# ScalarE's order in the seven-product FFN: the copy of the running sum ahead of a cast

## The chip, the cores and the metric

The kernel runs on one core of one Trainium2 chip. The metric is the device time of one execution in microseconds; the median of several runs counts. A separate execution was recorded by the hardware profiler, and all rows below come from it.

## The reference, cut to what matters

A diffusion step over 640 tokens (512 latent, 128 context), width 1024, four layers. Layers 0 and 3 mix tokens by attention, layer 1 by a recurrent scan, layer 2 by pooling. Each mixer is followed by a dense gated FFN with 2816 hidden columns:

```python
def swiglu(h, wg, wu, wd):
    return (jax.nn.silu(h @ wg) * (h @ wu)) @ wd
...
        fp = swiglu(modulate(yp, mp[3], mp[4]), ffn_wg[layer], ffn_wu[layer], ffn_wd[layer])
        yp = layer_norm(ALPHA * yp + mp[5] * fp, ln_g[layer, 1], ln_b[layer, 1])
```

The shifts, scales and gates of each layer come from a product of the condition with a 1024 x 6144 matrix.

## The kernel before

The kernel is written by hand: every engine has its own instruction list in program order, and semaphores couple the lists. What an engine does next is thus fixed by the order in which its list is written, and an instruction that waits holds up all behind it on its engine.

In layers 1 to 3 the FFN's products `h @ wg` and `h @ wu` are done by a scheme of seven block products for eight (Strassen's, in Winograd's form). Two hidden column tiles of 128 of one of the factors make a **set** (the first two tiles are done by ordinary products); sets with an even number give the gate (`wg`), sets with an odd number the other factor (`wu`), so sets 2p and 2p + 1 belong together. A layer has twenty sets in three **groups**, beginning at sets 0, 6 and 14. After the sets of a group come its eight **down blocks** with `wd`. The hidden columns and token halves are cut into quarters; a set has seven **products** 0 to 6, each of four 128-row tiles in three passes (weights and data are both split into a high and a low part, and high x high, low x high and high x low are added): 12 matmuls of 320 columns.

A product needs an **operand**: a 128 x 512 weight as high part `w_hi` and low part `w_lo`. ScalarE casts the high part (`high`, L2824), then the low part is subtracted off: for products 0, 1 and 5, whose operand is a raw weight (`w_raw`, `g_raw`), and for the down blocks by GpSimd (L1197), for products 2, 3, 4 and 6, whose operand is a sum of raw weights, by VectorE (`sum_low`, L3246). The sums are made by VectorE in PSUM (`weight_sums`, L3234, L3235, L3237, L3239), for the next set and at the beginning of a set's work. The operands stand in a ring of eight places. So the place of product j is filled, when it has been used, with the operand eight further on in the order: behind product 1 comes the operand of product 2 of the next set, a sum.

Products 0, 2, 4 and 5 of a set add up in one PSUM bank, the **running sum** (bank 4 in even sets, 7 in odd ones). Behind 0, 2 and 4 ScalarE copies it out (`corner_copied`, L2859, into `g_G` or `g_U`), and PE must not add the next product before that copy is done. VectorE adds the products of the other two banks to the copies: product 1 (L3297), product 3 (L3308), product 6 (L3320). Product 6 goes into the bank of product 3, so PE waits with it for L3308. PE's order in a set s is products 1, 2, 3, 4 of s, 0 of s + 1, 5 and 6 of s.

In an even set that doesn't open a group, the pair of sets before is finished: VectorE's last multiplication (L3323) makes `g_U`, ScalarE casts it in two instructions (`pair_activated`, L2839, `g_ahi`), VectorE subtracts the low part (L3212). In layers 1 and 2 VectorE also multiplies up the modulation of the next layer (`half_step`, L3262), in pieces that lie between L3246 and L3308 in most sets; layer 3 has none.

ScalarE's order in a set is written out in `seven`, with `after(j)` for the cast that the place of product j takes: before the change the cast behind product 1 (`after(1)`) stood ahead of `pair_activated` and of the copy behind product 2. That cast waits for the fourth sum of the next set:

```python
                    if j in SUM_ORDER and type(n) is not tuple:
                        act.wait_ge(s7.sum, at.sum + 4 * n + SUM_READ[j])
                        weight, width = ps[:, SUM_BANK[j], :], QUARTER
```

SP's queue loads the raw weights, and waits for the low parts and the sums that read the place before.

Of the kernel before, what the change touches and what calls it, by code (L numbers as in the profile page):

```python
# [269 lines left out]
def down_operand(g, c):  # L270

    return OPERAND_AT[("down", g, c), 0]
# [101 lines left out]
def build(nc, a, o):  # L374
    ctx = ExitStack()
    with ctx:
# [1797 lines left out]
        def _(act):  # L2174
# [619 lines left out]
            def seven(L):  # L2794
# [13 lines left out]
                def high(o):  # L2808

                    if o >= len(OPERANDS):  # L2810
                        return
                    if o < RING:
                        act.wait_ge(q.mm, q.at.mm + 1 + o // RS)
                    else:
                        act.wait_ge(s7.prod, at.prod + o - RING + 1)
                    n, j = OPERANDS[o]
# [3 lines that stand above are left out]
                    else:  # L2820
                        act.wait_ge(*seven_land(L, raw_chunk(o)))
                        weight, width = seven_weight(L, o)
                    s, c = weight_slot(L, o)
                    nc.scalar.copy(whi[:, s, c:c + width], weight).then_inc(s7.hi, 1)  # L2824
# [23 lines left out]
                def corner_copied(s, j):  # L2848


                    gated, o = s % 2 == 0, OPERAND_AT[s, j]
                    if not gated and j == 0:
                        act.wait_ge(q.lo, q.at.lo + 2 + s // 2 * 2)
                    elif s == 0:
                        act.wait_ge(q.act, q.at.act + (2 if j else 1))
                    elif gated:
                        act.wait_ge(s7.act, at.act + 4 * (s // 2 - 1) + (4 if j else 1))
                    act.wait_ge(s7.prod, at.prod + o + 1)
                    nc.scalar.copy((m.G if gated else m.U)[:, {0: 0, 2: 1, 4: 3}[j], :], ps[:, 4 if gated else 7, 0:HT]).then_inc(s7.copied, 1)  # L2859
# [21 lines left out]
                for g in range(GROUPS):  # L2881
                    for s in range(GROUP_SETS[g], GROUP_SETS[g + 1]):
                        opening, gated, more = s == GROUP_SETS[g], s % 2 == 0, s + 1 < GROUP_SETS[g + 1]
                        after = lambda j, n=s: high(OPERAND_AT[n, j] + RING)
                        if opening:
                            corner_copied(s, 0)
                            after(0)
                        if not gated:
                            act.wait_ge(s7.post, at.post + 3 * s)
                            af(m.G[:, 0:2, :], m.G[:, 0:2, :], ACT.Silu).then_inc(s7.silu, 1)  # L2890
                        after(1)
                        if gated and not opening:
                            pair_activated(s // 2 - 1)
                        corner_copied(s, 2)
                        after(2)
                        after(3)
                        corner_copied(s, 4)
                        after(4)
                        if more:
                            corner_copied(s + 1, 0)  # L2900
                            after(0, s + 1)
                        if gated:
                            act.wait_ge(s7.prod, at.prod + OPERAND_AT[s, 5] + 1)
                            af(m.G[:, 2, :], ps[:, 4, 0:HT], ACT.Silu, scale=-1.0).then_inc(s7.silu, 1)
                            act.wait_ge(s7.post, at.post + 3 * s + 2)
                            af(m.G[:, 3, :], m.G[:, 3, :], ACT.Silu, scale=-1.0).then_inc(s7.silu, 1)
                        after(5)
                        after(6)
                        for n in HALVES_OF[s]:
                            load_half(n + 2)  # L2910
                        if s < 4:
                            for kt in range(2 * s, 2 * s + 2):
                                af(x[:, kt, :], x[:, kt, :], ACT.Identity, bias=lna[:, 0, 1, kt:kt + 1],
                                   scale=lna[:, 0, 0, kt:kt + 1]).then_inc(q.xa, 1)
                    pair_activated(s // 2)
                    for c in range(KD):
                        o, now = down_operand(g, c), list(HALVES_OF[g, c])
                        high(o + RING)
                        for n in now[:-1]:
                            load_half(n + 2)  # L2920
                        high(o + 1 + RING)
                        for n in now[-1:]:
                            load_half(n + 2)
# [1192 lines left out]
```

## Time and profile before

| | |
|---|---|
| median of 3 runs | 3746.22 us (3743.66 to 3746.88) |
| profiled execution | 3750.71 us, span of its instructions 3748.9 us |
| mean granted TensorE clock | 0.961 of full speed |
| busy: PE, VectorE, ScalarE, GpSimd | 3336.6, 2713.0, 1319.7, 1625.5 us |
| seven-product sets and down blocks | layer 1 from 1774 to 2202, layer 2 from 2376 to 2796, layer 3 from 3287 to 3676 us |

The profile calls TensorE PE (its matmuls; PEld are its weight loads), VectorE DVE, ScalarE ACT and GpSimd POOL. L2859 is line 2859 of the kernel. A row of a timeline gives start and duration, and in brackets how long the engine had been idle and what released it. A row of the windows gives the stretch and its length, the busy time and number of instructions of PE, PEld, DVE, ACT and POOL, the granted clock (1.00 is full speed), the DMA share and GB/s. Times are counted from the span's start.

### The profile page before, as it was taken

To read this page: it belongs to the slowest core of one execution; us is meant where nothing else is said; L and a number is where in the kernel's file an instruction comes from. 1 tells how busy PE (TensorE), PEld (TensorE's weight loads), DVE (VectorE), ACT (ScalarE), POOL (GpSimd) and SP (SyncE) were. 2 spreads that over 40 slices of the span, in tenths; PEclk is the share of its full clock that TensorE was granted. 3 is DMA by queue.
4 is the path that set the end of the run, shared out by engine and by line. 5 is a ranking of instruction groups with operands and counts; after the bars stand their busy time and mean duration, and the time that the engine had idled before them with its cause. 6 is when DMAs were issued, how large, how long until landed. Compare 5 with 4: busy or idle time off the path is not lost.

```text
span 3748.9 us, 73200 instructions
## 1 busy us (share of the span) xinstructions
PE 3336.6 (89%) x30180; PEld 3122.8 (83%) x30180; DVE 2713.0 (72%) x4062; ACT 1319.7 (35%) x2682; POOL 1625.5 (43%) x1291
## 2 busy tenths in 40 slices
PE   7888999999799688889898994899998999989997
PEld 6677899999788688888898983898987777989997
DVE  6666788686862676648898999898988555664556
ACT  4333220001453355433523233524243333352432
POOL 4575466565456456444323232332333222443321
PEclk9999999999899799999999997999999999999999
DMA  7110234452255444221343421243432000222221
GB/s 249 54 60 24 79 130 152 135 164 85 102 188 167 101 100 102 64 96 56 120 145 110 144 94 39 81 155 110 150 112 72 29 18 18 63 75 74 89 65 54
DMA packets 236857, 367.67 MB, mean 98 GB/s; under 512 B 107056, under 2 KB 116464, under 8 KB 236400
## 3 DMA queue, kind: packets, MB, share of 16 engines
q1 hardware_dynamic: 178512, 250.83, 22.2%
q10 hardware_dynamic: 58016, 112.18, 9.0%
q8 instruction: 240, 3.93, 0.4%
q14 instruction: 89, 0.73, 0.1%
HBM read 326.41 MB, written 36.54 MB: 97 GB/s over the span
## 4 chain that ended last, share of the span: by engine, by line
PE 53%; DVE 31%; issue 6%; ACT 5%; DMA 2%; SPq 1%; POOL 0%; ACTq 0%; DVEq 0%; POOLq 0%
PE ps L1270 22%; PE ps L1487 10%; PE ps L1552 6%; DVE g_acc L3262 5%; PE ps L1699 3%; PE ps L1712 2%; PE ps L1730 2%; DVE w_lo L3246 2%; DVE ps L3235 1%; DVE x L3026 1%; DVE ps L3234 1%; DVE x L3115 1%; PE ps L1671 1%; DVE m_mx L3450 1%; PE ps L1339 1%
## 5 line engine op out<-in xcount | busy, mean ns | idle before, releaser
L1197 POOL TENSOR_TENSOR w_lo<-w_raw,w_hi 128x512 fp32r<-128x512 f32 (+1 forms) x258 | 362.1, 1406 | 715.7 <-ACT w_hi L2824 714.8
L1025 POOL TENSOR_SCALAR w_hi<-w_raw 128x1024 fp32r<-128x1024 f32 x168 | 195.8, 1165 | 596.2 <-PE ps L1270 329.0
L1487 PE MATMUL ps<-g_quarters,w_hi 128*128 128x320 f32 x1440 | 355.9, 322 | 56.3 <-DVE g_G L3308 16.8
L1487 PE MATMUL ps<-g_thi,w_hi 128*128 128x320 f32 x960 | 306.6, 319 | 51.2 <-ACT g_G L2859 45.3
L3262 DVE SCALAR_TENSOR_TENSOR g_acc<-g_half,silu_c,g_acc 128x512 f32<-128x512 f32 x336 | 310.4, 965 | 5.8 <-DMA g_half<-in_ada_w 1.8
L1487 PEld LDWEIGHTS ps<-g_quarters,w_hi 128*128 128x128 f32 x1440 | 259.4, 198 | 64.5 <-DVE g_G L3308 19.7
L1487 PE MATMUL ps<-g_tlo,w_hi 128*128 128x320 f32 x960 | 301.4, 314 | 0.0
L1487 PE MATMUL ps<-g_thi,w_lo 128*128 128x320 f32 x960 | 301.2, 314 | 0.0
L3026 DVE SCALAR_TENSOR_TENSOR x<-ps,mod,x 128x320 f32<-128x320 f32 x336 | 126.9, 434 | 182.3 <-PE ps L1552 93.4
L1030 POOL TENSOR_TENSOR w_lo<-w_raw,w_hi 128x512 fp32r<-128x512 f32 x168 | 256.7, 1528 | 0.0
L2824 ACT CAST w_hi<-w_raw 128x512 fp32r<-128x512 f32 (+1 forms) x258 | 155.7, 607 | 271.9 <-PE ps L1552 192.1
L1028 POOL TENSOR_TENSOR w_lo<-w_raw,w_hi 128x512 fp32r<-128x512 f32 x168 | 243.1, 1447 | 14.1
L1552 PE MATMUL ps<-g_ahi,w_hi 128*128 128x320 f32 x1056 | 242.3, 311 | 0.0
L1552 PE MATMUL ps<-g_ahi,w_lo 128*128 128x320 f32 x1056 | 241.1, 310 | 0.0
L1552 PE MATMUL ps<-g_alo,w_hi 128*128 128x320 f32 x1056 | 241.1, 310 | 0.0
L1487 PEld LDWEIGHTS ps<-g_thi,w_hi 128*128 128x128 f32 x960 | 184.1, 192 | 64.8 <-ACT g_G L2859 51.6
L2824 ACT CAST w_hi<-ps 128x512 fp32r<-128x512 f32 x240 | 136.7, 593 | 272.5 <-DVE ps L3239 200.7
L1487 PE MATMUL ps<-g_quarters,w_lo 128*128 128x320 f32 x720 | 230.2, 320 | 0.0
L2999 DVE SCALAR_TENSOR_TENSOR f_acc<-f_unit,silu_c,f_acc 128x512 f32<-128x512 f32 x196 | 225.4, 1190 | 3.1
L3246 DVE TENSOR_TENSOR w_lo<-ps,w_hi 128x512 fp32r<-128x512 f32 x240 | 161.7, 685 | 59.9 <-ACT w_hi L2824 57.9
L1487 PEld LDWEIGHTS ps<-g_tlo,w_hi 128*128 128x128 f32 x960 | 184.4, 192 | 0.0
L1487 PEld LDWEIGHTS ps<-g_thi,w_lo 128*128 128x128 f32 x960 | 184.3, 192 | 0.0
(507 smaller groups left out, 9548.6 us busy)
## 6 DMA issues: line engine op xcount, KB each, us to landing
w_raw<-in_w SPq DMA_DIRECT2D x256, 512.0 KB, 3.6
g_half<-in_ada_w ACTq DMA_DIRECT2D x96, 512.0 KB, 4.0
f_unit<-in_ada_w ACTq DMA_DIRECT2D x28, 1024.0 KB, 5.7
w_raw<-in_w SPq DMA_DIRECT2D x64, 256.0 KB, 2.9
g_raw<-in_w SPq DMA_DIRECT2D x30, 512.0 KB, 3.6
up_scratch<-r_o ACTq DMA_DIRECT2D x40, 320.0 KB, 2.5
ada_ring<-in_ada_w SPq DMA_DIRECT2D x8, 1024.0 KB, 6.6
late_step<-in_ada_w SPq DMA_DIRECT2D x32, 256.0 KB, 3.5
```

The costliest lines, as they stand in the source:

```text
L1025: nc.gpsimd.tensor_scalar(whi[:, slot, :], raw[:, raw_slot, :], 1.0, 0.0, ALU.mult, ALU.add).then_inc(w_hi_done, 1)
L1028: nc.gpsimd.tensor_tensor(wlo[:, slot, 0:half], raw[:, raw_slot, 0:half], whi[:, slot, 0:half].bitcast(F32), ALU.subtract)
L1030: nc.gpsimd.tensor_tensor(wlo[:, slot, half:], raw[:, raw_slot, half:], whi[:, slot, half:].bitcast(F32), ALU.subtract).then_inc(w_split, 1)
L1197: nc.gpsimd.tensor_tensor(wlo[:, s, c:c + width], weight, whi[:, s, c:c + width].bitcast(F32), ALU.subtract).then_inc(q.plo, 1)
L1270: last = mm(ps[:, 2 * b + h, 0:HT], w, half(r, h), start=kt == 0 and n < 2, stop=kt == KT - 1 and n >= 4)
L1487: last = mm(ps[:, bank, 0:HT], wt, r, start=first and k == 0 and n == 0, stop=k == 3 and n == 2, skip_group_check=not first)
L1552: last = mm(ps[:, 2 * b + h, 0:HT], wt, r[:, k, h * HT:(h + 1) * HT], start=n == 0 and i < 2, stop=n == tiles - 1 and i >= 4)
L2824: nc.scalar.copy(whi[:, s, c:c + width], weight).then_inc(s7.hi, 1)
L2999: last = stt(acc[:, cd, :], unit[:, k, :], by, acc[:, cd, :], ALU.mult, ALU.add)
L3026: last = stt(xs, ps[:, 2 * b + h, t0:t1], gate[:, c, cd:cd + 1], xs, ALU.mult, ALU.add)
L3246: tt(wlo[:, w, c:c + QUARTER], ps[:, SUM_BANK[j], :], whi[:, w, c:c + QUARTER].bitcast(F32), ALU.subtract).then_inc(s7.dlo, 1)
L3262: last = stt(acc[:, cd, :], unit, by, acc[:, cd, :], ALU.mult, ALU.add)
```

## The change

One line moves: `after(1)` goes from ahead of `pair_activated` and the copy behind product 2 to behind them. Nothing else is changed.

```diff
@@ -2888,10 +2888,10 @@
                         if not gated:
                             act.wait_ge(s7.post, at.post + 3 * s)
                             af(m.G[:, 0:2, :], m.G[:, 0:2, :], ACT.Silu).then_inc(s7.silu, 1)
-                        after(1)
                         if gated and not opening:
                             pair_activated(s // 2 - 1)
                         corner_copied(s, 2)
+                        after(1)
                         after(2)
                         after(3)
                         corner_copied(s, 4)
```

ScalarE's order in set 2 of layer 1, an even set that doesn't open a group, from the one order to the other (`w_hi<-ps` are casts of sums, `g_ahi` the pair's casts, `g_G<-ps` copies of the running sum; L2913 scales the residual, in the first four sets of a layer only):

```order
 L2835 DMA g_half<-in_ada_w 128x2x512
 L2913 ACTIVATE x<-x,lna 128x640 x2
-L2824 CAST w_hi<-ps 128x512
-L2839 CAST g_ahi<-g_U 128x640 x2
-L2859 COPY g_G<-ps 128x320
-L2824 CAST w_hi<-ps 128x512 x2
+L2839 CAST g_ahi<-g_U 128x640 x2
+L2859 COPY g_G<-ps 128x320
+L2824 CAST w_hi<-ps 128x512 x3
 L2859 COPY g_G<-ps 128x320
 L2824 CAST w_hi<-w_raw 128x512
```

The cast for product 2 of set 3 has moved behind the two casts of the pair and the copy behind product 2, and stands with the casts for products 3 and 4.

In set 1 of layer 1, an odd set, there is no pair to cast:

```order
 L2890 ACTIVATE g_G<-g_G 128x640
-L2824 CAST w_hi<-ps 128x512
-L2859 COPY g_U<-ps 128x320
-L2824 CAST w_hi<-ps 128x512 x2
+L2859 COPY g_U<-ps 128x320
+L2824 CAST w_hi<-ps 128x512 x3
 L2859 COPY g_U<-ps 128x320
 L2824 CAST w_hi<-w_raw 128x512
```

There the cast has moved behind the copy alone. In the last set of a group the operand eight further on is a raw weight of the group's second down block, and that cast moves behind the copy. The lists of PE, VectorE, GpSimd and SP are the same in both kernels.

## Rows read from the trace of the kernel before

**Rows 1.** The chain that ended last, shares of the span by engine.
```profile
PE 53%; DVE 31%; issue 6%; ACT 5%; DMA 2%; SPq 1%; POOL 0%; ACTq 0%; DVEq 0%; POOLq 0%
```

**Rows 2.** Windows of layer 3's sets 6, 8, 9, 5 and layer 2's 10, 8, 0.
```profile
3435.96:3448.28 12.32, 12.32 (x87) 12.32 (x86) 5.89 (x11) 6.19 (x13) 4.08 (x3) 1.00 0.16 43
3460.96:3475.27 14.31, 12.59 (x87) 12.32 (x85) 9.10 (x14) 6.92 (x14) 4.08 (x3) 1.00 0.25 75
3475.27:3487.94 12.67, 12.58 (x86) 12.32 (x85) 9.38 (x15) 5.73 (x11) 4.62 (x3) 1.00 0.29 83
3366.54:3377.88 11.34, 10.82 (x75) 10.56 (x74) 2.94 (x6) 5.01 (x9) 9.01 (x7) 1.00 0.37 104
2587.77:2604.28 16.51, 12.85 (x86) 12.32 (x85) 14.22 (x18) 7.03 (x14) 4.48 (x3) 1.00 0.40 128
2559.04:2575.12 16.08, 14.13 (x87) 13.87 (x85) 13.51 (x21) 6.92 (x14) 4.29 (x3) 0.89 0.29 96
2383.00:2401.20 18.20, 15.54 (x84) 15.22 (x85) 10.74 (x14) 8.60 (x18) 7.44 (x5) 0.83 0.36 116
```

**Rows 3.** PE's waits in layers 1, 2, 3: total us, times, longest.
```profile
PE ps L1487 <- ACT g_G L2859: 14.9, 8, 2.2
...
PE ps L1487 <- ACT g_G L2859: 15.6, 8, 2.7
...
PE ps L1487 <- ACT g_G L2859: 14.7, 8, 2.7
```

**Rows 4.** Timeline of PE, layer 3, set 8: the start of product 4.
```profile
3468.13 0.41 PE L1487 MATMUL ps<-g_thi,w_hi 128*128 128x320 f32 x1 [1.72 <-ACT g_G L2859]
```

**Rows 5.** Timeline of ScalarE in the same set.
```profile
3465.91 0.58 ACT L2824 CAST w_hi<-ps 128x512 fp32r<-128x512 f32 x1 [4.13 <-DVE ps L3239]
3466.39 1.35 ACT L2839 CAST g_ahi<-g_U 128x640 fp32r<-128x640 f32 x2
3467.65 0.43 ACT L2859 COPY g_G<-ps 128x320 f32<-128x320 f32 x1
```

**Rows 6.** Timeline of VectorE in the same set.
```profile
3461.68 0.49 DVE L3323 TENSOR_TENSOR g_U<-g_U,g_G 128x320 f32<-128x320 f32 x1
...
3465.13 0.70 DVE L3239 TENSOR_TENSOR ps<-w_raw,ps 128x512 f32<-128x512 f32 x1
...
3470.70 0.49 DVE L3308 TENSOR_TENSOR g_G<-g_G,ps 128x320 f32<-128x320 f32 x1 [0.39 <-ACT g_G L2859]
```

**Rows 7.** Timeline of VectorE, layer 2, set 10.
```profile
2591.94 0.69 DVE L3239 TENSOR_TENSOR ps<-w_raw,ps 128x512 f32<-128x512 f32 x1
2593.97 1.56 DVE L3212 TENSOR_TENSOR g_alo<-g_U,g_ahi 128x640 fp32r<-128x640 f32 x2 [1.33 <-ACT g_ahi L2839]
...
2601.88 0.49 DVE L3308 TENSOR_TENSOR g_G<-g_G,ps 128x320 f32<-128x320 f32 x1
```

**Rows 8.** Timeline of PE in the same set: the start of product 6.
```profile
2602.42 0.41 PE L1487 MATMUL ps<-g_quarters,w_hi 128*128 128x320 f32 x1 [1.94 <-DVE g_G L3308]
```

**Rows 9.** Timelines of PE and ScalarE, layer 2, set 0, around product 4.
```profile
2389.58 0.31 PE L1487 MATMUL ps<-g_tlo,w_hi 128*128 128x320 f32 x1
2392.55 0.54 PE L1487 MATMUL ps<-g_thi,w_hi 128*128 128x320 f32 x1 [2.66 <-ACT g_G L2859]
...
2391.59 0.58 ACT L2824 CAST w_hi<-ps 128x512 fp32r<-128x512 f32 x1 [5.04 <-DVE ps L3239]
```

**Rows 10.** Timeline of ScalarE, layer 3, set 5: the cast behind product 1.
```profile
3368.50 0.62 ACT L2824 CAST w_hi<-w_raw 128x512 fp32r<-128x512 f32 x1 [0.50 <-PE ps L1487]
```

**Rows 11.** Timeline of PE, layer 1, set 4: matmuls at the lower clock.
```profile
1850.44 0.47 PE L1487 MATMUL ps<-g_thi,w_lo 128*128 128x320 f32 x1
1850.71 0.47 PE L1487 MATMUL ps<-g_tlo,w_hi 128*128 128x320 f32 x1
```

**Rows 12.** Timeline of ScalarE, layer 3, set 6.
```profile
3438.98 0.59 ACT L2824 CAST w_hi<-ps 128x512 fp32r<-128x512 f32 x1 [1.83 <-DVE ps L3239]
```

**Rows 13.** Timeline of VectorE, layer 3, set 9.
```profile
3479.05 0.69 DVE L3239 TENSOR_TENSOR ps<-w_raw,ps 128x512 f32<-128x512 f32 x1
```

## The prediction

> **What bounds the kernel now.** I read the chain of waits first: PE has 53% of the path and VectorE 31% [rows 1], so in some stretch PE waits for others. The windows of single sets show where. Set 6 of layer 3 opens its group and has no wait: 12.32 us, which is 84 matmuls at 0.147 us, 1.76 us for each of seven products. That is PE's floor for any set. Set 8 of the same layer takes 14.31, set 9 12.67, set 10 of layer 2 16.51 [rows 2]. The list of PE's waits says for whom: in each layer eight waits of 14.7 to 15.6 us in total end with ScalarE's copy into g_G (L2859) [rows 3]. Eight a layer are set 0 and the seven even sets that don't open a group.
>
> In the timeline of set 8, layer 3, PE starts product 4 at 3468.13 after 1.72 us of idleness [rows 4]. ScalarE explains it: the cast for set 9's sum 2 starts at 3465.91, then the pair's two casts (3466.39), then the copy (3467.65) [rows 5]. Yet product 2, which that copy reads, ended at 3460.96 + 2 x 1.76 = 3464.48, and the pair's last input (L3323) at 3462.17. ScalarE stood at the head of its queue for VectorE's fourth sum, over at 3465.83 [rows 6]. Two works that were ready, pair and copy, stood behind one that wasn't.
>
> **The change, part by part.** Nothing is added or removed; in each set the cast `after(1)` goes behind the pair's casts and the copy.
>
> *Even sets, layer 3.* Pair casts: 1.35 us from 3462.25, over by 3463.6. The copy then waits for product 2 only: 3464.48 plus 0.2 (what the later copies need behind a product), over by 3465.1. Product 3 ends at 3466.24, so product 4 follows without a gap. The moved cast is not late: the sums end at 3465.83, when ScalarE is free again; it and the two behind it end by 3467.5, before product 4 ends (3468.0) and the next copy is due. VectorE has room: in the old order L3308 ended at 3471.19 [rows 6], while product 5, ahead of the one that needs it, ended at 3460.96 + 14.31 - 1.76 = 3473.5. So the set falls to the floor: 14.31 - 12.32 = 1.99, seven times: **13.9 us**. What is late next is nothing on PE: the copy after product 4 has 0.5 us of room.
>
> *Odd sets, layer 3.* The copy ends a few tenths earlier than behind the cast: 12.67 - 12.32 = 0.35, seven times: **2.5 us**.
>
> *Even sets, layers 1 and 2.* The same wait goes, but product 6 waits for L3308, and there VectorE carries the next layer's modulation (L3262) between. In set 10 of layer 2 its sums end at 2592.63, then it idles 1.33 us for the pair's casts [rows 7]. With the pair cast early it goes on at once, and L3308 ends 1.27 us earlier (2602.37 to 2601.10; a few hundredths stay between instructions). PE starts product 6 at 2602.42 now, released by L3308 after 1.94 us of idleness [rows 8]. It would be there six products after the set's start, at 2587.77 + 10.56 = 2598.33, and wait to 2601.15, some 2.8, and the set gains VectorE's 1.27, not PE's 1.99: fourteen sets, **17.8 us**. Bounds: 0 if the gap turns the clock down (below), 1.99 if VectorE's own work shrank with it.
>
> *Odd sets, layers 1 and 2.* Mostly VectorE is last there; bounds 0 and 14 x 0.35 = 4.9; I take **1**.
>
> *Set 0 of each layer.* In layer 2 it takes 18.20 us. PE's last matmul of product 3 began at 2389.58; product 4, which could have begun 0.15 later, did at 2392.55, after the copy behind the cast [rows 9], and ran at a clock that had fallen: the window of set 0 has 0.83 [rows 2]. After the change product 4 starts at 2389.73, product 0 of set 1 ends at 2393.25; the casts behind the sums (three, 1.6 us from 2391.59) put the next copy at 2393.2 to 2393.6, so 0.4 us of wait stays; then two products, over at 2397.17 against 2401.20: 4.03, three layers: **12.1 us**. If the lower clock stayed it would be 2.7.
>
> *What is moved past.* In sets 0, 6 and 14 the casts come later by up to a copy, where PE has no need for them yet. In the last set of a group the moved cast is of a down weight: from 3368.50 [rows 10] to behind the copy that follows product 2, 2.1 us later. GpSimd's low part and SP's load of the chunk four blocks on follow it by as much. Cover: PE begins the down products when the set ends, at 3377.88 [rows 2], 7 us after the moved cast, and this weight is for their second block. Nothing; without the cover 9 x 2.1 = 19 us. GpSimd's other work hangs on casts that keep their place.
>
> Sum: 13.9 + 2.5 + 17.8 + 1 + 12.1 = 47.3 us.
>
> *The clock.* Set 8 of layer 2, with one such wait, shows a granted clock of 0.89; set 10, with two, kept 1.00 [rows 2]. At the lower of the two levels, 1.2 GHz, matmuls start 0.267 us apart (1850.44, 1850.71) [rows 11] for 0.147, so one product run wholly at it costs 12 x 0.12 = 1.44. The change takes away twenty-four gaps and lengthens the one before product 6 in up to fourteen sets. Bounds: 0 and 14 x 1.44 = 20 us; since sets like set 8 already run with a fall, I take three new ones, **4 us**. The Trainium skill, "TensorE: Matmul & The Clock Gate", section "Why this matters for your kernels", speaks against the change here: idle gaps between bursts of matmuls bring the half clock back. [...] The windows above show waits of two microseconds with a fall and without.
>
> So 43.3 us: 3750.7 - 43.3 = 3707.4 for the profiled execution. That execution lies 4.5 us over the median of the runs shown, 3746.2, against which I forecast 3746.2 - 43.3 = 3702.9, **3703 us**.
>
> **The rivals.**
> A, the forecast: 3695 to 3711 (the clock at 0 to 12, the odd sets of layers 1 and 2 at up to 4.9).
> B, *the clock eats layers 1 and 2*: each longer gap before product 6 is followed by a fall that lands on product 6, which VectorE then waits for. 1.44 x 14 = 20 lost: gain 47.3 - 20.2 = 27.1, 3719. For it: set 8's 0.89. Against: set 10's 1.00, and the falls that go with the removed gaps.
> C, *VectorE gives way*: in layers 1 and 2 its work between the sums and L3308 shrinks by 0.72 us a set, since casts and copies that ran beside it are gone from there; PE's whole 1.99 counts fourteen times, 10.1 more, and no new fall: gain 57.4, 3688.8. For it: L3308 ended 9.7 us after the sums in set 10 [rows 7]; a tenth of that would do. Against: its instructions stay as many.
> D, *slower*: ScalarE's queue now hangs on PE. The casts of three sums stand behind the copy, the copy behind product 2; if VectorE comes to its low parts first, it waits, and with it L3308, product 6 and the next set. Set 6 of layer 3 shows the size: its cast started at 3438.98 [rows 12], product 2 ends at 3439.48, so the cast behind the copy would start at 3439.48 + 0.2 + 0.43 = 3440.11, 1.13 later. In the 34 sets of layers 1 and 2 with such casts, 38.4 us, their own gain gone, against 13.9 + 2.5 + 12.1 = 28.5 elsewhere: 9.9 slower, 3756. It decides from 0.84 us a set (28.5 / 34). Against: in even sets the copy would be over 4.15 us after the start (two products, 0.2, and 0.43 of its own), the sums at 4.86; in set 9, which is odd, the sums end at 3479.74 [rows 13], 0.3 us after the copy would.
> E, *the wait only moves*: product 5 waits for the copy after product 4, now behind three casts, and takes all 2 us: 3746. Against: the casts are over 0.5 us before.
>
> **How the numbers follow.** Chances: A 0.65, B 0.15, C 0.10, D 0.04, E 0.06. The likeliest is 3703. Low end 3691 (most of C lies under it), high end 3720 (B's time, and little over it); D, E and most of C stay out, some 18%. Faster by over 0.2% (7.5 us, about what a measurement of this kernel can tell): A, B, C, 0.90. Same: E, 0.06. Slower: D, 0.04.
>
> **What would show it.** Right: PE's waits on L2859 in layers 1 to 3 fall from 45 us to under 5; even sets of layer 3 at 12.3; the gap before product 6 in layers 1 and 2 grows to 2.8, VectorE's wait before L3212 gone; set 0 at 14.2. Wrong: low clock in most even sets of layers 1 and 2 (B); VectorE's waits on L2824 grow (D); PE's waits on L2859 stay as large, at product 5 (E).

## The result, and the profile after

| | before | after |
|---|---|---|
| median | 3746.55 us (4 runs, 3743.66 to 3747.83) | 3711.36 us (4 runs, 3708.84 to 3716.17) |
| profiled execution | 3750.71 us, span 3748.9 | 3716.17 us, span 3714.3 |
| mean granted clock | 0.961 | 0.960 |

The ratio is 0.9909, 95% interval 0.9891 to 0.9926: 35.2 us faster by the medians, where 43.3 were forecast. The profiled execution is the slowest of the four; the other three took 3708.84 to 3713.5.

The chain of waits has moved as it should [rows 1]: PE has more of the path, ScalarE and VectorE less.

```profile
PE 57%; DVE 29%; issue 5%; ACT 3%; DMA 2%; SPq 1%; POOL 1%; ACTq 0%; DVEq 0%; POOLq 0%
```

The windows of sets, columns as in [rows 2]: layer 3's sets 8 and 9, then layer 2's sets 10, 8, 16, 2 and 0, then layer 3's set 0.

```profile
3437.13:3449.45 12.32, 12.32 (x87) 12.32 (x86) 8.91 (x14) 7.04 (x14) 4.08 (x3) 1.00 0.27 87
3449.45:3461.77 12.32, 12.32 (x87) 12.32 (x86) 9.29 (x15) 5.83 (x11) 4.63 (x3) 1.00 0.27 86
2575.78:2590.85 15.07, 12.58 (x87) 12.32 (x85) 14.11 (x18) 7.14 (x14) 4.25 (x3) 1.00 0.48 141
2545.36:2562.77 17.41, 13.43 (x87) 13.16 (x85) 15.78 (x21) 7.25 (x14) 4.52 (x3) 0.95 0.36 118
2725.67:2741.72 16.05, 14.10 (x87) 13.83 (x85) 13.78 (x19) 7.25 (x14) 4.51 (x3) 0.90 0.34 107
2400.21:2416.26 16.05, 13.55 (x86) 13.28 (x85) 14.13 (x18) 8.77 (x16) 4.27 (x3) 0.93 0.43 132
2373.70:2387.89 14.19, 14.01 (x85) 13.72 (x85) 10.69 (x14) 8.51 (x18) 7.40 (x5) 0.90 0.45 149
3278.80:3293.79 14.99, 14.99 (x85) 14.99 (x85) 10.70 (x14) 8.61 (x18) 7.44 (x5) 0.81 0.21 71
```

Layer 3 is at PE's floor, in even sets (14.31 before) and odd ones (12.67). In layer 2, set 10 fell from 16.51 to 15.07, but set 8 *rose* from 16.08 to 17.41, with VectorE busy for 15.78 us where it was 13.51 [rows 2]. That row is where the search for the missing microseconds begins; that the old order too can give this set more than 17.4 us is shown further down.

The list of PE's waits, in layers 1, 2 and 3 (total us, times, longest):

```profile
PE ps L1487 <- DVE g_G L3308: 18.7, 7, 4.0
...
PE ps L1487 <- ACT g_U L2859: 1.5, 3, 0.5
...
PE ps L1487 <- DVE g_G L3308: 18.7, 7, 4.0
...
PE ps L1487 <- ACT g_U L2859: 1.5, 3, 0.5
...
PE ps L1487 <- ACT g_U L2859: 1.5, 3, 0.5
```

The eight waits on `g_G` from L2859 [rows 3] are gone in all three layers. In their place PE waits before product 6 for VectorE's L3308, in all seven even sets of layers 1 and 2. Before, the same list had these rows for it, layer 1 and layer 2:

```profile
PE ps L1487 <- DVE g_G L3308: 11.5, 7, 3.3
...
PE ps L1487 <- DVE g_G L3308: 5.3, 4, 1.9
```

So three of layer 2's even sets had no such wait before. VectorE's waits in layer 2, before and then after:

```profile
DVE w_lo L3246 <- ACT w_hi L2824: 14.5, 13, 3.3
DVE g_alo L3212 <- ACT g_ahi L2839: 10.3, 9, 1.3
```

```profile
DVE w_lo L3246 <- ACT w_hi L2824: 12.6, 11, 3.0
...
DVE g_alo L3212 <- ACT g_ahi L2839: 1.0, 2, 0.7
```

The wait for the pair's casts is all but gone (10.3 us before, 1.0 after), and the moved casts are not late: the wait on L2824 fell too.

ScalarE's timeline in layer 3, set 8, which answers to [rows 5]:

```profile
3437.85 1.35 ACT L2839 CAST g_ahi<-g_U 128x640 fp32r<-128x640 f32 x2
3440.90 0.43 ACT L2859 COPY g_G<-ps 128x320 f32<-128x320 f32 x1 [1.70 <-PE ps L1487]
3442.08 1.56 ACT L2824 CAST w_hi<-ps 128x512 fp32r<-128x512 f32 x3 [0.75 <-DVE ps L3239]
```

The copy now waits for PE alone, and the three casts go off when the sums are there. VectorE's and PE's timelines in layer 2, set 10, which answer to [rows 7] and [rows 8]:

```profile
2580.55 1.55 DVE L3212 TENSOR_TENSOR g_alo<-g_U,g_ahi 128x640 fp32r<-128x640 f32 x2
...
2583.61 4.80 DVE L3262 SCALAR_TENSOR_TENSOR g_acc<-g_half,silu_c,g_acc 128x512 f32<-128x512 f32 x4
2588.45 0.49 DVE L3308 TENSOR_TENSOR g_G<-g_G,ps 128x320 f32<-128x320 f32 x1
```

```profile
2588.99 0.41 PE L1487 MATMUL ps<-g_quarters,w_hi 128*128 128x320 f32 x1 [2.49 <-DVE g_G L3308]
```

In this set, from which the forecast was drawn, all came close to what was worked out: no idleness before L3212, L3308 at 12.67 us after the set's start for 14.11 (1.44 us earlier, where 1.27 were forecast).

Where the time went, by class of set. Each entry is a sum over the sets of the class of what they shortened by; a set's length goes from its first matmul on PE's timeline to that of the next.

| | forecast | layer 1 | layer 2 | layer 3 | measured |
|---|---|---|---|---|---|
| even sets, layer 3 | 13.9 | | | 13.9 | 13.9 |
| odd sets, layer 3 | 2.5 | | | 2.5 | 2.5 |
| set 0 | 12.1 | 4.05 | 4.05 | 3.25 | 11.3 |
| odd sets, layers 1 and 2 | 1 | 1.4 | 0.3 | | 1.7 |
| even sets, layers 1 and 2 | 17.8 - 4 | 6.7 | 1.6 | | **8.3** |
| opening and last sets, down blocks | 0 | 2.1 | -0.2 | | 2.0 |
| sum (from the unrounded entries) | 43.3 | 14.3 | 5.8 | 19.7 | 39.8 |

The rest of the program, whose instructions are the same, took some 5 us longer in this execution, which makes the 34.6 us between the two spans. Over thirteen traces of kernels that issue the same instructions ahead of layer 1's sets, that part took 1770.2 to 1780.8 us, with no order in it that goes with the experiments. So comparisons of one or two per mille below are made by sets and not by medians. Sets vary too: the run with the change in the opening sets alone, described further down, has the old order in the even sets, and there the seven of layers 1 and 2 took 114.4 and 116.6 us, where the trace of before has 116.9 and 112.0. With that run in place of before, the 8.3 of the table would be 10.5.

### The profile page after: what moved, and what is told of

Its sections match the earlier page's. It is cut to its first block, busy times and chain, and to the rows that moved or that the text cites. A ratio compares the mean times of both kernels' runs of the same rounds, so it can differ in the third digit from the quotient of the medians.

```text
span 3714.3 us, 73200 instructions
## 1 busy us (share of the span) xinstructions
PE 3325.2 (90%) x30180; PEld 3122.3 (84%) x30180; DVE 2708.3 (73%) x4062; ACT 1323.3 (36%) x2682; POOL 1630.0 (44%) x1291
## 4 chain that ended last, share of the span: by engine, by line
PE 57%; DVE 29%; issue 5%; ACT 3%; DMA 2%; SPq 1%; POOL 1%; ACTq 0%; DVEq 0%; POOLq 0%
PE ps L1270 22%; PE ps L1487 13%; PE ps L1552 6%; DVE g_acc L3262 5%; PE ps L1699 3%; PE ps L1712 2%; PE ps L1730 2%; DVE x L3026 1%; DVE w_lo L3246 1%; DVE x L3115 1%; PE ps L1671 1%; DVE m_mx L3450 1%; PE ps L1339 1%; DVE x L3102 1%; DVE ps L3695 1%
## 5 line engine op out<-in xcount | busy, mean ns | idle before, releaser
L3262 DVE SCALAR_TENSOR_TENSOR g_acc<-g_half,silu_c,g_acc 128x512 f32<-128x512 f32 x336 | 309.0, 961 | 4.9 <-DMA g_half<-in_ada_w 0.8
L3026 DVE SCALAR_TENSOR_TENSOR x<-ps,mod,x 128x320 f32<-128x320 f32 x336 | 126.9, 434 | 182.1 <-PE ps L1552 94.1
L2824 ACT CAST w_hi<-w_raw 128x512 fp32r<-128x512 f32 (+1 forms) x258 | 154.8, 607 | 271.6 <-PE ps L1552 192.9
L3246 DVE TENSOR_TENSOR w_lo<-ps,w_hi 128x512 fp32r<-128x512 f32 x240 | 159.0, 685 | 56.3 <-ACT w_hi L2824 54.7
L2824 ACT CAST w_hi<-ps 128x512 fp32r<-128x512 f32 x240 | 131.7, 591 | 133.9 <-DVE ps L3239 65.9
```

The source lines that it names most:

```text
L3026: last = stt(xs, ps[:, 2 * b + h, t0:t1], gate[:, c, cd:cd + 1], xs, ALU.mult, ALU.add)
L3246: tt(wlo[:, w, c:c + QUARTER], ps[:, SUM_BANK[j], :], whi[:, w, c:c + QUARTER].bitcast(F32), ALU.subtract).then_inc(s7.dlo, 1)
L3262: last = stt(acc[:, cd, :], unit, by, acc[:, cd, :], ALU.mult, ALU.add)
```

## The experiments

**The two works that moved, one at a time.** First the copy alone ahead of the cast, with the pair's casts behind it:

```diff
-                        if gated and not opening:
-                            pair_activated(s // 2 - 1)
                         corner_copied(s, 2)
                         after(1)
+                        if gated and not opening:
+                            pair_activated(s // 2 - 1)
```

> As the changed kernel, but in the even sets the copy of the running sum stands first, then the cast that waits for the sums, then the two casts of the pair. PE's wait at product 4 is gone as in the change, VectorE's wait of 1.33 us before L3212 is back. Theory 1 (in layers 1 and 2 VectorE sets the end of an even set, so only its wait counts there): the even sets of layers 1 and 2 fall back to about 16 us, the gap before product 6 grows by some 1.3 over the change's, layer 3 keeps all its gain (even sets 12.3, since L3308 has 2 us of room); in all about 8 to 15 us slower than the change, 3720 to 3726. Theory 2 (PE's wait for the copy is what the change took away everywhere): layers 1 and 2 as in the change, 3711.

Measured: 3729.14 us, ratio 0.9952 (0.9935 to 0.9968). In layer 3 the whole gain is there (even and odd sets at 12.32). In layers 1 and 2 the even sets are slower than before the change: 119.1 and 121.6 us for seven, where they were 116.9 and 112.0. Layer 2's set 2 in its window:

```profile
2402.10:2419.58 17.48, 13.96 (x86) 13.70 (x85) 13.81 (x18) 8.67 (x16) 4.39 (x3) 0.90 0.36 121
```

PE is early and then waits 3.5 us before product 6. Product 6 begins 14.24 us after the set's start, 0.4 earlier than before the change (14.65), but then runs mostly at the lower clock: the last of its matmuls starts 3.1 us after the first, for 1.7 before. Twelve of the fourteen even sets of layers 1 and 2 have a granted clock of 0.96 or less here, five before the change. Where PE sets the end, the copy is the gain; where VectorE does, the copy alone gives 0.4 us, and the fall of the clock behind the longer wait takes more.

Then the pair's casts alone ahead, the copy behind the cast as before:

```diff
-                        corner_copied(s, 2)
                         after(1)
+                        corner_copied(s, 2)
```

> As the changed kernel, but the cast stands between the pair's casts and the copy: only the pair is moved ahead; odd and opening sets are as in the kernel before. VectorE's wait before L3212 is gone, PE waits at product 4 for the cast and the copy (sums at 4.86 after the set's start, 0.6 and 0.4 more: product 4 at about 6.0 for 5.28, a gap of 0.7). Theory 1: even sets of layers 1 and 2 as in the change (L3308 is last), layer 3's even sets at 13.0, its odd sets at 12.67, set 0 at 18.2 in all layers: a gain of some 9 (layers 1 and 2) and 9 (layer 3), 3728. Theory 2: even sets of layers 1 and 2 lose 0.7 as well, some 10 us more, 3738.

Measured: 3729.05 us, 0.9948 (0.9931 to 0.9964). Layer 3's even sets begin product 4 some 0.65 us late (13.07 us a set). Set 0, in the old order here, takes 18.3, 16.7 and 16.7 us: in layers 2 and 3 its product 4 ran at full clock, so some 1.5 us of the 4.05 that the change gains in set 0 are a fall of the clock that went with the wait. But in layers 1 and 2 the even sets are *better* than with the whole change: 105.1 and 107.1 for 110.2 and 110.4, which is 11.8 + 4.9 = 16.7 us of gain against the 17.8 of the forecast. Sets 2 and 16 of layer 2:

```profile
2406.07:2421.17 15.10, 12.86 (x87) 12.34 (x85) 14.13 (x18) 8.70 (x16) 4.10 (x3) 1.00 0.43 139
2732.88:2746.55 13.67, 12.85 (x86) 12.32 (x85) 12.91 (x19) 7.06 (x14) 4.64 (x3) 1.00 0.31 97
```

After the change both took 16.05. Set 2 has the same VectorE work (14.13) but no fall of the clock; set 16 has no fall either, and VectorE is busy for 12.91 instead of 13.78. So VectorE's gain was about rightly worked out, and with the *copy* ahead as well, which layer 3 needs, layers 1 and 2 lose 5.1 and 3.2 us of it, 3.3 in each layer in sets 2 and 16: by the clock, and by something that lengthens VectorE's work. Set 8 is no part of this: with the pair alone it took 15.70 us in layer 1 and 17.53 in layer 2.

**Is it VectorE's load that keeps layers 1 and 2 from the gain?** The modulation's pieces (L3262) on 32 of 512 columns, so that most of the modulation of layers 2 and 3 is left out, with the change and without:

```diff
-                                last = stt(acc[:, cd, :], unit, by, acc[:, cd, :], ALU.mult, ALU.add)
+                                last = stt(acc[:, cd, 0:32], unit[:, 0:32], by, acc[:, cd, 0:32], ALU.mult, ALU.add)
```

> The changed kernel with VectorE's multiply-add for the next layer's modulation (L3262) done on 32 of 512 columns: the same number of instructions and waits, the modulations of layers 2 and 3 are left out for the most part. Beside it the kernel before with the same cut. Theory 1 (VectorE's load is what kept layers 1 and 2 from the gain of layer 3): with the load gone each of the three layers gains some 19 to 20 us between the two orders, 55 to 60 together, and even sets of layers 1 and 2 stand at 12.3. Rival (the clock, or run-to-run differences outside these stages, took the rest): the difference stays near 35.

> The kernel before with the multiply-add L3262 on 32 of 512 columns (the modulations of layers 2 and 3 left out for the most part). Theory 1: layers 1 and 2 look like layer 3 before: even sets 14.3, odd 12.7, set 0 18.2, so some 30 us less in each, 3680 or so, and 55 to 60 us over the changed order with the same cut. Rival: some 35 over it.

Measured: 3613.49 us (0.9641, 0.9625 to 0.9657) with the change, 3671.35 (0.9794, 0.9775 to 0.9814) without. The difference is 57.9 us, inside what was expected. Layer 2's set 10 without the change and with it:

```profile
2532.48:2546.79 14.31, 12.59 (x86) 12.32 (x85) 9.83 (x18) 6.92 (x14) 4.08 (x3) 1.00 0.35 112
```

```profile
2506.60:2518.92 12.32, 12.32 (x87) 12.32 (x85) 10.88 (x18) 7.03 (x14) 4.09 (x3) 1.00 0.41 130
```

These are layer 3's figures, 14.31 and 12.32: freed of this load on VectorE, the one line is worth about as much in each of the three layers. (Sets 4 and 12 stay at 13.5 with the change, since L3308 still comes 1.0 us late there.)

**What lengthens VectorE's work.** In layer 2's set 8, before: VectorE, and GpSimd's two low parts.

```profile
2568.53 2.85 DVE L3262 SCALAR_TENSOR_TENSOR g_acc<-g_half,silu_c,g_acc 128x512 f32<-128x512 f32 x4
```

```profile
2570.85 1.70 POOL L1197 TENSOR_TENSOR w_lo<-w_raw,w_hi 128x512 fp32r<-128x512 f32 x1 [9.61 <-ACT w_hi L2824]
2572.87 1.29 POOL L1197 TENSOR_TENSOR w_lo<-g_raw,w_hi 128x512 fp32r<-128x512 f32 x1 [0.32 <-ACT w_hi L2824]
```

The same after:

```profile
2553.43 4.79 DVE L3262 SCALAR_TENSOR_TENSOR g_acc<-g_half,silu_c,g_acc 128x512 f32<-128x512 f32 x4
```

```profile
2553.68 1.65 POOL L1197 TENSOR_TENSOR w_lo<-w_raw,w_hi 128x512 fp32r<-128x512 f32 x1 [6.12 <-ACT w_hi L2824]
2555.44 1.56 POOL L1197 TENSOR_TENSOR w_lo<-g_raw,w_hi 128x512 fp32r<-128x512 f32 x1
```

Four pieces take 2.85 us where GpSimd hardly touches them, and 4.79 us beside both subtractions. The subtractions came 8.32 us after the set's start (2553.68 - 2545.36) instead of 11.81 (2570.85 - 2559.04). The casts that release them stand behind the copy after product 4, which the change made earlier. But 1.3 us of the difference is the clock: before the change, product 4 of this set ran mostly at the lower one, and with it at full clock the same order has the first subtraction at 10.53 (layer 2 of the run with the opening sets alone). Layer 1 before the change had product 4 of its set 8 at full clock:

```profile
1968.50 4.84 DVE L3262 SCALAR_TENSOR_TENSOR g_acc<-g_half,silu_c,g_acc 128x512 f32<-128x512 f32 x4
```

So the old order has the collision too. That set took 18.69 us (VectorE busy for 15.92) before the change and 17.40 after it, and layer 2's rise from 16.08 to 17.41 can't be put down to the change alone.

Set 16 shows the copy's part by itself, since its old order is alike in both layers (15.08 us, clock 1.00). With the pair alone ahead, in layer 2:

```profile
2741.64 2.47 DVE L3262 SCALAR_TENSOR_TENSOR g_acc<-g_half,silu_c,g_acc 128x512 f32<-128x512 f32 x2
2741.95 1.61 POOL L1197 TENSOR_TENSOR w_lo<-w_raw,w_hi 128x512 fp32r<-128x512 f32 x1 [6.68 <-ACT w_hi L2824]
2743.71 1.54 POOL L1197 TENSOR_TENSOR w_lo<-g_raw,w_hi 128x512 fp32r<-128x512 f32 x1 [0.15 <-ACT w_hi L2824]
```

With the copy ahead too, which is the change:

```profile
2734.42 3.35 DVE L3262 SCALAR_TENSOR_TENSOR g_acc<-g_half,silu_c,g_acc 128x512 f32<-128x512 f32 x2
2733.99 1.56 POOL L1197 TENSOR_TENSOR w_lo<-w_raw,w_hi 128x512 fp32r<-128x512 f32 x1 [5.94 <-ACT w_hi L2824]
2735.76 1.47 POOL L1197 TENSOR_TENSOR w_lo<-g_raw,w_hi 128x512 fp32r<-128x512 f32 x1 [0.20 <-ACT w_hi L2824]
```

The first subtraction came 0.75 us earlier in the set, so that it had begun before the first piece. Both pieces were then held up and not one: 3.35 us for 2.47. The two engines take turns here. In the trace of the change, 66 pieces began while a subtraction of 512 columns was running, and every one ended 0.55 to 0.67 us after that subtraction's end, whether 0.1 or 1.3 us of it were left; a piece alone takes 0.75. The other way round, 83 subtractions that began during a piece ended 1.12 to 1.24 us after its end, and one alone takes 1.30.

The test: GpSimd's low parts on 64 columns instead of 384 or 512, so that most of them are left out, in the kernel with the change.

```diff
-                        nc.gpsimd.tensor_tensor(wlo[:, s, c:c + width], weight, whi[:, s, c:c + width].bitcast(F32), ALU.subtract).then_inc(q.plo, 1)
+                        nc.gpsimd.tensor_tensor(wlo[:, s, c:c + 64], weight[:, 0:64], whi[:, s, c:c + 64].bitcast(F32), ALU.subtract).then_inc(q.plo, 1)
```

> The changed kernel with GpSimd's subtraction of the low parts in the seven-product stage done on 64 of 384 or 512 columns (most of the low parts of the raw weights are left out). Theory 3 (in layers 1 and 2 GpSimd's subtractions, which the earlier copies start earlier, fall on VectorE's multiply-adds L3262 and stretch them from 0.75 to 1.28 us): L3262 falls to about 0.75 on the mean, VectorE's busy time in an even set from 14.1 to under 12, its wait no longer ends last, even and odd sets of layers 1 and 2 come near 12.3 and each of these layers saves 25 to 35 us: 3640 to 3660. Rival (VectorE's instructions take their own time whatever GpSimd does): L3262 stays at 0.96, the time within 5 us of the change, 3706 to 3711.

Measured: 3628.06 us, 0.968 (0.9663 to 0.9696), beyond what was expected: even sets of layers 1 and 2 at 89.9 us for seven, 20 under the change's. VectorE's groups of instructions in layer 2's sets (count, busy us, mean ns, idle before), with the change and then with the short low parts:

```profile
L3262 DVE SCALAR_TENSOR_TENSOR g_acc<-g_half,silu_c,g_acc 128x512 f32<-128x512 f32 x157 | 143.6, 956 | 2.3 <-DMA g_half<-in_ada_w 0.4
L3246 DVE TENSOR_TENSOR w_lo<-ps,w_hi 128x512 fp32r<-128x512 f32 x79 | 52.2, 684 | 12.9 <-ACT w_hi L2824 12.6
...
L3235 DVE TENSOR_TENSOR ps<-w_raw 128x512 f32<-128x512 f32 x9 | 14.0, 1556 | 0.0
```

```profile
L3262 DVE SCALAR_TENSOR_TENSOR g_acc<-g_half,silu_c,g_acc 128x512 f32<-128x512 f32 x159 | 113.8, 756 | 3.3 <-DMA g_half<-in_ada_w 1.4
L3246 DVE TENSOR_TENSOR w_lo<-ps,w_hi 128x512 fp32r<-128x512 f32 x79 | 52.3, 684 | 17.7 <-ACT w_hi L2824 17.0
...
L3235 DVE TENSOR_TENSOR ps<-w_raw 128x512 f32<-128x512 f32 x9 | 7.2, 796 | 0.0
```

VectorE issues the same instructions, but L3262 falls from 956 to 756 ns and that form of L3235 from 1556 to 796, while L3246, which reads one operand from PSUM, stays at 684. The Trainium skill, "SBUF — State Buffer", section "Who interferes with whom", says that a VectorE instruction with two SBUF inputs contends with a GpSimd instruction that reads SBUF, and one with at most one SBUF input (outside certain fast modes) does not. The rows agree with it for these three forms.

**What the clock costs.** Twelve more matmuls ahead of product 6 in the even sets of layers 1 and 2, into the bank of product 1, which VectorE has read by then, where PE else waits for L3308:

```diff
+                    if L < DEPTH - 1 and s % 2 == 0 and not opening:
+                        pe.wait_ge(s7.post, at.post + 3 * s + 1)
+                        pe.wait_ge(s7.dlo, at.dlo + 4 * s + 4)
+                        w, c = weight_slot(L, OPERAND_AT[s, 6])
+                        for n in range(12):
+                            mm(ps[:, 5, 0:HT], whi[:, w, c:c + P], m.quarters[:, 1, 1, 0, n % 4, :], start=True, stop=True)
```

> The changed kernel with twelve more matmuls of 320 columns (1.76 us, into the bank of product 1 when that has been read, so they change nothing) ahead of PE's wait for product 6 in the even, non-opening sets of layers 1 and 2, where the changed kernel's PE waits 2 to 4.2 us. Clock theory (a good part of what was lost against the forecast is the lower clock behind these longer gaps): the clock in sets 2, 8 and 16 stays at 1.00, these sets lose 0.8 to 1.5 us each, some 6 to 8 us in all, 3704. Theory 3 alone (VectorE's length, the clock beside the point): no difference within 3 us of 3711.

Measured: 3707.12 us, 0.9898 (0.988 to 0.9917). Sets 2, 16 and 8 of layer 2:

```profile
2393.03:2408.13 15.10, 14.34 (x99) 14.08 (x97) 14.14 (x18) 8.77 (x16) 4.28 (x3) 1.00 0.41 141
2715.77:2730.34 14.57, 14.35 (x98) 14.08 (x97) 13.81 (x19) 7.25 (x14) 4.54 (x3) 1.00 0.42 122
2536.56:2554.61 18.05, 15.79 (x98) 15.53 (x97) 15.80 (x21) 7.24 (x14) 4.56 (x3) 0.91 0.34 115
```

Sets 2 and 16 lose their falls (16.05 each in the change), set 8 does not. Even sets: 107.9 and 108.6 for 110.2 and 110.4, so in them the falls that the filling removes cost about 2.4 + 1.8 = 4.2 us. Of the 2.4 us that set 16 takes more in the change than with the pair alone (16.05 for 13.67), 1.5 are thus the clock (16.05 for 14.57) and 0.9 VectorE's longer pieces. By the medians the two kernels can't be told apart.

**The two orders, each where it is better.** In layers 1 and 2 the even sets take the order pair, cast, copy; all else as in the change:

```diff
                         if gated and not opening:
                             pair_activated(s // 2 - 1)
+                            if ahead:
+                                after(1)
                         corner_copied(s, 2)
-                        after(1)
+                        if not (ahead and gated and not opening):
+                            after(1)
```

> As the changed kernel, but in the even, non-opening sets of layers 1 and 2 the cast stands between the pair's casts and the copy (the order of the run with the pair alone ahead); layer 3, the opening and the odd sets as in the change. Theory 3: there the copy ahead of the cast brings nothing to VectorE and starts GpSimd's subtractions earlier, on the multiply-adds; the even sets of layers 1 and 2 go from 110.3 to about 106 us a layer: 8 us better than the change, 3703. Rival (the 4 us a layer were chance of that run): as the change, 3711.

Measured: 3705.35 us, 0.9888 (0.9872 to 0.9905). Even sets of layers 1 and 2 at 107.5 and 107.7, so 2.7 us a layer better than the change, with sets 2 and 16 at 15.1 and 13.65 in both layers as with the pair alone, and set 8 at 17.00 and 17.86; by the medians it is 6 us, with intervals that overlap.

**The change in the opening sets alone.** All other sets as before:

```diff
+                        if not opening:
+                            after(1)
                         if gated and not opening:
                             pair_activated(s // 2 - 1)
                         corner_copied(s, 2)
-                        after(1)
+                        if opening:
+                            after(1)
```

> The change in the opening sets 0, 6 and 14 of each layer alone; all other sets in the order before. The change's trace has set 0 shorter by 4.05, 4.05 and 3.25 us in the three layers, 11.3 in all, and sets 6 and 14 by nothing. If set 0 gains by itself: 3735 (3732 to 3739), set 0 at 14.2 us, PE's waits on L2859 still seven times a layer. If set 0's gain hangs on the other sets' order (the next set's cast comes earlier or later with it): less than 5 us, over 3741.

Measured: 3739.30 us, 0.9977 (0.9966 to 0.9988), with set 0 at 14.30, 14.38 and 15.22. Its gain is its own, about a quarter of the whole. The other sets have the old order here and show how much that order varies by itself: set 8 took 16.06 us in layer 1 and 18.34 in layer 2, before the change 18.69 and 16.08. Each time the shorter one is the one with the low clock in product 4, where the four pieces of L3262 add up to 3.0 us and not to 4.9 or more.

**Take VectorE's pieces out of the way.** With the change, the pieces go behind L3308 in the even sets that don't open a group:

```diff
-                        for n in HALVES_OF[s]:
+                        late = gated_set and not opening
+                        for n in HALVES_OF[s] if not late else ():
                             half_step(n)
...
                         tt(D[:, 3, :], D[:, 3, :], ps[:, 6, 0:HT], ALU.add).then_inc(s7.post, 1)
+                        for n in HALVES_OF[s] if late else ():
+                            half_step(n)
```

> The changed kernel with VectorE's multiply-adds in the even, non-opening sets moved from ahead of L3308 to behind it (same work, other order). If VectorE's load sets the end of these sets, its waits for product 6 (about 1 us a set, since product 6 itself waits for L3308 behind the multiply-adds) can close but not more: even sets from 15.8 on the mean to about 14.5, 14 sets, 15 to 20 us less, 3691 to 3696; the gap before product 6 is gone, and PE waits at another place. If it is the place of L3308 in VectorE's order rather than its load that costs: the even sets come to 12.3 to 13, 40 us less. If the later low parts of products 4 and 6 then hold up the next set: no gain, 3711 or more.

Measured: 3683.26 us, 0.9832 (0.9815 to 0.9851), 28 us under the change. Layer 2's sets 8 and 3, and PE's waits in that layer (L3309 is the line L3308, one further down):

```profile
2524.75:2537.07 12.32, 12.32 (x86) 12.32 (x85) 12.21 (x17) 7.14 (x14) 3.91 (x3) 1.00 0.38 125
...
2396.93:2412.33 15.40, 13.64 (x87) 13.38 (x85) 14.34 (x22) 7.46 (x13) 3.94 (x3) 0.92 0.47 137
```

```profile
PE ps L1487 <- DVE g_U L3309: 12.9, 7, 5.0
```

The even sets of layers 1 and 2 are at the floor, with VectorE busy 99% of set 8; part of the wait is now in odd sets (98.6 and 97.5 us for seven, 90.8 and 90.7 after the change).

And the pieces late in the same way, with ScalarE's order of before, to see what the one line is worth there:

```diff
+                        after(1)
                         if gated and not opening:
                             pair_activated(s // 2 - 1)
                         corner_copied(s, 2)
-                        after(1)
```

> The kernel before (ScalarE's cast ahead of pair and copy) with the modulation's pieces behind L3308 in the even sets that don't open a group. The same with the change's order ran 3683. Theory 1 (what the change lost against its sum in layers 1 and 2 it lost to the pieces that lie between the sums and L3308): with the pieces out of the way the one line is worth its whole sum, 45 to 50 us, so this kernel runs 3728 to 3733, with even sets of all layers at 14.3. Theory 2 (the lateness of VectorE itself, wherever the pieces lie): the line is worth the 35 us it measured, and this kernel runs about 3718.

Measured: 3735.12 us, 0.9957 (0.9943 to 0.9971). The line is worth 3735.1 - 3683.3 = 51.9 us by the medians, and 52.2 by the stages of layers 1 to 3 (17.1, 15.5 and 19.6). The forecast's sum without the clock was 47.3.

**How far it goes.** The pieces late in the odd sets too and in the opening sets, in all of them, and then (`and more`, with the pieces of a group's last set where the change has them) in all but the last set of a group:

```diff
                         if not gated_set:
                             dve.wait_ge(s7.post, post + 2)
                             stt(U[:, 3, :], U[:, 3, :], -1.0, G[:, 3, :], ALU.mult, ALU.mult).then_inc(s7.act, 1)
+                        for n in HALVES_OF[s] if not gated_set and more else ():
+                            half_step(n)
```

> The change, with the modulation's pieces (L3262) behind the addition of product 3 in all sets of layers 1 and 2: in even sets behind L3308, in odd sets behind the addition that answers to it. With the even sets alone done so the median was 3683, even sets at 12.4 us, odd sets at 14.0 in the mean, with waits of about 2 us before product 6 in sets 3, 9 and 11 and 5 in set 13. Theory 1 (VectorE's order, not its total, is what holds product 6): the odd sets lose those waits too, 14 sets by about 0.8 us, 3672 (3665 to 3680). Theory 2 (VectorE's total work in layers 1 and 2 is now the bound: it is 97 to 99% busy there): the waits come back elsewhere, before product 5 or the next set's sums, 3680 to 3690.

> The change, with the modulation's pieces behind the addition of product 3 in all even sets and in the odd sets that don't end a group; in the last set of a group they stay where the change has them. With all sets done so the median was 3691: the sets of layers 1 and 2 took 258 and 257 us for 269 and 267 with the even sets alone, but the down blocks behind them 142 for 130, since VectorE came to them late. Theory 1 (the lateness comes from the last set of a group, whose pieces were put behind the addition): the sets keep some 10 us of gain a layer less what set 13 loses again (5), the down blocks go back to 130 to 132: 3671 to 3680. Theory 2 (VectorE's total work is the bound, and what isn't waited for in the sets is waited for in the down blocks): 3685 to 3692.

Measured: 3690.86 us (0.9848, 0.9834 to 0.9862) and 3681.94 (0.9815, 0.9801 to 0.9828). PE's waits in layer 2, first the one and then the other (L3026 adds a down block to the residual, and frees its bank):

```profile
PE ps L1487 <- DVE x L3026: 10.3, 2, 5.4
```

```profile
PE ps L1487 <- DVE g_U L3308: 8.2, 3, 5.7
PE ps L1487 <- DVE x L3026: 6.1, 2, 3.2
```

With all sets late, the sets get 10 us a layer shorter than with the even ones alone, and the rest of the stage (down blocks and opening products) 15 us longer. With the last set of a group left as it was, that rest is as with the even sets alone, but set 13 takes 20.1 us for 18.0. From the first matmul of the sets to the last of the down blocks, layers 1 and 2 take 444.6 and 443.7 us with the even sets alone, 449.2 and 449.0 with all, 441.7 and 443.7 with all but the last. The interval of either run overlaps that of the even sets alone, so neither is shown to be better than that; the two don't overlap each other, and the second is the faster. The wait wanders with the pieces, to the end of a group. Whether another number of pieces for those sets would gain was not tried.

## Why the prediction was right, and which term was off

The time lies in the range, 8 us over the likeliest value and at the edge of rival A (3695 to 3711). The bottleneck was read rightly: ready work stood behind a cast that wasn't, and the terms for layer 3 (13.9 and 2.5) came out to the tenth, set 0 at 11.3 for 12.1 (the clock in layer 3's set 0 is 0.81, and it takes 14.99 where 14.2 were worked out). PE's waits for `g_G` on L2859 are gone, VectorE's wait before L3212 too, and the wait before product 6, for which 2.8 were worked out, is 18.7 / 7 = 2.7 in the mean.

**The step that was off** is "the set gains VectorE's 1.27, not PE's 1.99: fourteen sets, 17.8 us". Measured: 8.3 (10.5 against the run with the opening sets alone). The run with the filled waits puts another 4.2 down to the clock, for which 4 were forecast; so without these falls it is 12.5. That 4 and 4.2 agree is luck: three new falls were forecast, six came (sets 2, 8 and 16 in both layers), and the filling removed four of them. Two things were wrong in the term.

- *One set stood for fourteen.* Set 10 of layer 2 gained 1.44. But layer 2 had four such waits before, not seven: in sets 4, 8 and 12 L3308 came in time, because PE was late itself and, as the 0.89 of set 8 shows [rows 2], at a lower clock. There PE's gain ran into VectorE at once: these three went from 16.07, 16.08 and 16.06 us to 15.46, 17.41 and 15.94. The order of the instructions alone doesn't fix this: in layer 1 the same three sets took 17.10, 18.69 and 16.99 us before the change. How many sets are of the short form decides much of the difference between the 6.7 and the 1.6 of the table.
- *L3262 was taken to keep its length.* It depends on whether GpSimd subtracts beside it, and the change moved GpSimd's subtractions further forward than the pieces: in set 16, where both orders are at full clock until product 6, 2.0 us (2733.99 - 2725.67 = 8.32 after the set's start, for 10.31) against 1.4, and two pieces took 3.35 us for 2.46. VectorE's busy time in the seven even sets of layer 2 grew from 96.2 to 100.5 us (sums of the windows' column), in layer 1 from 100.1 to 100.5; the run with the opening sets alone has 99.5 and 97.1 with the old order, so the 4.3 are not the change's alone. The sentence "GpSimd's other work hangs on casts that keep their place" was true of ScalarE's list and wrong of the time: a cast that keeps its place in the list comes earlier when what stands before it does. That the short low parts brought the even sets to 89.9 shows the collision to be a cause; how much of the 4.3 us is due to the moved subtractions was separated for set 16 alone (0.9).

Of the rivals, B's mechanism is there at a fifth of its price (4.2 of 20.2): falls in sets 2, 8 and 16, none in 4, 10 and 18. The run with the pair last, where the waits before product 6 are longer, comes nearer to what B would have looked like. C did not come: VectorE's work in these sets didn't shrink. D did not come: VectorE's wait on L2824 fell from 14.5 to 12.6 us in layer 2. E did not come either: of the waits on L2859 1.5 us a layer are left.

On the clock, sets 10 and 2 of layer 2 have the same wait of 2.5 us before product 6 and granted clocks of 1.00 and 0.93, and set 16, with a shorter wait (2.0), has 0.90. The Trainium skill, "TensorE: Matmul & The Clock Gate", section "Why this matters for your kernels", names long idle gaps between bursts of matmuls as what brings the half clock back; the trace agrees for the longest wait (4.0 us in set 8, clock 0.95), but here a wait of 2.0 us had a fall behind it as well.

## What to carry to other kernels

When an in-order engine waits, look for work behind the waiting instruction that is ready, and move it ahead; the gain is PE's wait where PE is last, and only the second engine's wait where another is last. Work it out for each kind of set: one that has no wait now may get one. And when work comes earlier, all that hangs on it comes earlier too: ask which instruction on a shared path it will now run beside, and with what length. One layer of one trace is a weak measure of the order before: compare the same sets in several layers and traces.

## What the hardware showed that was not expected

- VectorE's L3262 (128 x 512, two operands in SBUF) takes 2.85 us for four where GpSimd hardly runs beside them, and 4.79 beside two subtractions; the mean over layer 2 falls from 956 to 756 ns when the subtractions are short. The two take turns: a piece that begins during a subtraction ends 0.55 us after it, whenever it began. A shift of GpSimd's work by 0.75 us was enough to make two pieces take 3.35 us for 2.47 (set 16), though no semaphore makes the pieces wait for the subtractions.
- A fall of the clock can shorten a set that VectorE ends: set 8 in the old order took 16.08 and 16.06 us with the low clock in product 4, and 18.69 and 18.34 without it there, since GpSimd's subtractions then came behind most of VectorE's pieces.
- The longer wait is not the one after which the clock falls: in layer 2, set 10 (2.5 us, clock 1.00) against set 16 (2.0 us, 0.90) and set 2 (2.5 us, 0.93). Filling the wait with matmuls removes the falls in sets 2 and 16 and not the one in set 8. What decides stays open.
